# Memory input and output gains read later, and the small weights split ahead of the second megabyte of the second projection

### What does this kernel compute?

```python
mem_n = rms_norm(mem, mem_norm)
h = x
h = h + hybrid_mixer(rms_norm(h, mix_norm[l]), w_in[l], b_forget[l], w_alpha_up[l], ...)
h = h + memory_cross_attention(rms_norm(h, cross_norm[l]), mem_n, ...)
...
def hybrid_mixer(h, w_in, b_forget, w_alpha_up, b_alpha, fox_out_gain, gla_out_gain, w_out):
    fq, fk, fv, ff, gq, gk, gv, gg, ga = jnp.split(h @ w_in, offsets, axis=-1)   # ff: 8 columns, ga: 16
    fox = forgetting_attention(fq, fk, fv, ff + b_forget)
    fox = rms_norm(fox, fox_out_gain)
    log_a = log_sigmoid(ga @ w_alpha_up + b_alpha) / GLA_GATE_TAU
    gla = gla_chunked(gq, gk, gv, log_a)
    gla = rms_norm(gla, gla_out_gain) * silu(gg)
    return concatenate([fox, gla]) @ w_out
```

### What does the change do?

Four things are changed. VectorE takes all four slices of the first chunk, where GpSimd took the fourth. VectorE splits the small weights ahead of chunk 3 instead of behind it, and ahead of the copy of two constants. The memory input (1 MB), which ScalarE's queue issued after the fourth turn of the input, and the two output gains (256 KB each), which SP issued ahead of chunk 3, are issued by SP behind chunks 4 and 5, with signals of their own for the gains. The gains of the memory's norm and of the next one (512 KB each) are issued by ScalarE behind the eviction of `gg` instead of ahead of it.

```diff
--- before.py
+++ after.py
@@ -94,7 +94,7 @@
 DEPTH = {"fox": 3, "cross": 3, "diff": 4, "na": 3}
 SCORE_SCALE = {"mix": 64 ** -0.5, "cross": 128 ** -0.5, "diff": 64 ** -0.5, "na": 64 ** -0.5}
 SCALED = list(SCORE_SCALE)
-MIX_LOADS = 9
+MIX_LOADS = 7
 
 
 SUMS = ["mix_out", "cross_out", "ffn1_0", "diff_out", "ffn2_0", "ffn1_1", "na_out", "ffn2_1"]
@@ -335,6 +335,7 @@
         x_landed, const_landed, mixw_landed, mem_landed = (
             [sem(f"x_landed{i}") for i in range(4)], sem("const_landed"), sem("mixw_landed"), sem("mem_landed"))
         first_landed, first_hi, first_lo = [sem(f"first_landed{k}") for k in range(4)], sem("first_hi"), sem("first_lo")
+        gla_gain_landed, fox_gain_landed = sem("gla_gain_landed"), sem("fox_gain_landed")
         ident_landed, first_gain = sem("ident_landed"), sem("first_gain")
         router_landed, diffw_landed = sem("router_landed"), sem("diffw_landed")
         nab_landed, namask_landed = sem("nab_landed"), sem("namask_landed")
@@ -556,10 +557,13 @@
             sp.dma_start(w_alpha[0:16, :], a["w_alpha_up"][0]).then_inc(mixw_landed, 16)
             sp.dma_start(mixc, a["consts"][:, C_TRI:C_CAUSAL + 2 * P]).then_inc(mixw_landed, 16)
             sp.dma_start(mask_words[:, :], a["masks"]).then_inc(mixw_landed, 16)
-            sp.dma_start(fox_gain, row(a["fox_out_gain"][0], 512)).then_inc(mixw_landed, 16)
-            sp.dma_start(gla_gain, row(a["gla_out_gain"][0], 512)).then_inc(mixw_landed, 16)
             load(3, columns(w_in, 4, OFF["gqk"]))
-            for name in PROJ[2:6]:
+            projection("gv")
+            sp.wait_ge(turned, 4)
+            sp.dma_start(mem[:, :, :], a["mem"][0].rearrange("(t p) c -> p t c", p=P)).then_inc(mem_landed, 16)
+            sp.dma_start(gla_gain, row(a["gla_out_gain"][0], 512)).then_inc(gla_gain_landed, 16)
+            sp.dma_start(fox_gain, row(a["fox_out_gain"][0], 512)).then_inc(fox_gain_landed, 16)
+            for name in PROJ[3:6]:
                 projection(name)
             projection("xk")
             projection("xv")
@@ -1272,10 +1276,7 @@
                             weights(1)
                         for k in range(4):
                             if (half, t) == (0, 0):
-                                if k < 2:
-                                    pe.wait_ge(first_lo, k + 1)
-                                else:
-                                    pe.wait_ge(lo_v_done if k == 2 else lo_p_done, 1)
+                                pe.wait_ge(first_lo if k < 3 else lo_v_done, k + 1 if k < 3 else 1)
                             c = slice(512 * k, 512 * k + 512)
                             last = products(psum[:, t, :], x_hi[:, t, 4 * half + k, :], x_lo[:, t, 4 * half + k, :],
                                             w_hi[:, half, c], w_lo[:, half, c], half == 0 and k == 0, half == 1 and k == 3)
@@ -1834,14 +1835,13 @@
             split_through(1)
             take_turn("mix", 2)
             take_turn("mix", 3)
-            act.dma_start(mem[:, :, :], a["mem"][0].rearrange("(t p) c -> p t c", p=P)).then_inc(mem_landed, 16)
             split_through(2)
             for t in range(NT):
                 act.wait_ge(x_landed[t], 16)
                 act.wait_ge(x_landed[2 + t], 16)
                 square("mix", t, x[:, t, :])
+            take_projection("gg")
             load_gains(NORM_AT["mix"] + 2)
-            take_projection("gg")
             take_projection("gqk")
             take_q("gla", gqT)
             act.wait_ge(logits_in, 1)
@@ -2153,6 +2153,7 @@
             def take_fox(g):
 
                 dve.wait_ge(head_rstd, g + 1)
+                dve.wait_ge(fox_gain_landed, 16)
                 out_ = y[:, g, 0:512]
                 link(dve.tensor_tensor(out_.rearrange("p (h d) -> p h d", h=8),
                                        psum[:, 6 + g, :].rearrange("p (h d) -> p h d", h=8),
@@ -2428,10 +2429,10 @@
 
             def first_parts(ks):
                 for k in ks:
-                    dve.wait_ge(first_hi, k + 1)
+                    dve.wait_ge(first_hi if k < 3 else hi_done, k + 1 if k < 3 else 1)
                     c = slice(512 * k, 512 * k + 512)
                     dve.tensor_tensor(w_lo[:, 0, c], raw[:, 0, c], w_hi[:, 0, c].bitcast(F32),
-                                      ALU.subtract).then_inc(first_lo if k < 2 else lo_v_done, 1)
+                                      ALU.subtract).then_inc(first_lo if k < 3 else lo_v_done, 1)
 
             def first_input(i):
                 t, half = turn_part("mix", i)
@@ -2444,7 +2445,7 @@
             first_parts((0, 1))
             take_turn("mix", 0)
             first_input(1)
-            first_parts((2,))
+            first_parts((2, 3))
             take_turn("mix", 1)
             first_input(2)
             first_input(3)
@@ -2455,11 +2456,10 @@
             take_turn("mix", 2)
             take_turn("mix", 3)
             dve.wait_ge(const_landed, 16)
-            split_through(PROJ_CHUNK["gqk"] + 1)
-
+            split_through(PROJ_CHUNK["gqk"])
             dve.wait_ge(mixw_landed, 16 * MIX_LOADS)
+            split_small(w_small, w_small_parts)
             dve.tensor_copy(mixc_r, mixc[:, 0:2 * P])
-            split_small(w_small, w_small_parts)
             split_through(PROJ_CHUNK["gqk"] + 2)
             dve.wait_ge(logits_done, 1)
             dve.tensor_copy(smallT, psum[0:24, 4, 0:S]).then_inc(small_out, 1)
@@ -2843,9 +2843,7 @@
                 ahead[0] = base + 3 * groups + 1
 
             pool.memset(zeros[:, :], 0.0).then_inc(zeros_ready, 1)
-            pool.wait_ge(hi_done, 1)
-            pool.tensor_tensor(w_lo[:, 0, 1536:2048], raw[:, 0, 1536:2048], w_hi[:, 0, 1536:2048].bitcast(F32),
-                               ALU.subtract).then_inc(lo_p_done, 1)
+            pool.sem_inc(lo_p_done, 1)
             ahead[0] = 1
             split_through(2)
             pool.wait_ge(const_landed, 16)
@@ -2864,6 +2862,7 @@
             pool.sem_inc(gain_used, 1)
             split_through(PROJ_CHUNK["xv"] + 1)
 
+            pool.wait_ge(gla_gain_landed, 16)
             pool.wait_ge(gla_o_out, 1)
             for t in range(NT):
                 head_norm(y[:, t, 512:1024].rearrange("p (h d) -> p h d", h=4), fb[:, 0:512].rearrange("p (h d) -> p h d", h=4),
```

### Where does the old version spend its time?

One profiled execution on the slowest core, in us unless ns is written; L12 is line 12 of the kernel. 1 busy time (PEld: TensorE's weight loads), 2 busy tenths in 40 slices (PEclk: granted clock), 3 DMA queues, 4 the chain that ended last, 5 costly groups with the idle time before them and its releaser, 6 DMA issues.

```text
span 1587.4 us, 20907 instructions
## 1 busy us (share of the span) xinstructions
PE 1507.0 (95%) x7237; PEld 1226.2 (77%) x7237; DVE 903.3 (57%) x1030; ACT 805.5 (51%) x932; POOL 883.5 (56%) x439
## 2 busy tenths in 40 slices
PE   4989888999999989999998999999999999999998
PEld 3767777677877768888776788887888777878886
DVE  4364667997777763334757733346333575763333
ACT  4443444776767654444547544435444445654443
POOL 3354622679999965555533555556555552165553
PEclk8889998999999999999999999999999999999999
DMA  9533343999899966555542676556556563265540
GB/s 315 183 108 119 95 136 120 309 348 355 307 348 345 336 229 205 187 185 186 192 153 80 212 241 193 187 189 198 185 186 191 170 221 107 75 201 190 185 159 27
DMA packets 186984, 315.71 MB, mean 199 GB/s; under 512 B 14736, under 2 KB 105504, under 8 KB 186784
## 3 DMA queue, kind: packets, MB, share of 16 engines
q1 hardware_dynamic: 180960, 301.74, 57.2%
q10 hardware_dynamic: 5952, 13.00, 2.4%
HBM read 313.65 MB, written 1.05 MB: 198 GB/s over the span
## 4 chain that ended last, share of the span: by engine, by line
PE 82%; DVE 8%; issue 3%; ACT 2%; POOL 2%; SPq 1%; DMA 1%; DVEq 0%; POOLq 0%; ACTq 0%
PE psum L591 18%; PE psum L593 18%; PE psum L592 18%; PE psum L825 5%; PE psum L827 5%; PE psum L826 5%; DVE sb_w_lo L1982 3%; PE psum L964 2%; PE psum L966 1%; PE psum L965 1%; PE psum L799 1%; PE psum L1197 1%; ACT sb_w_hi L1531 1%; PE psum L1119 1%; PE psum L637 1%
## 5 line engine op out<-in xcount | busy, mean ns | idle before, releaser
L2764 POOL TENSOR_TENSOR sb_w_lo<-sb_raw,sb_w_hi 128x768 fp32r<-128x768 f32 (+1 forms) x273 | 775.5, 2851 | 564.4 <-ACT sb_w_hi L1531 564.2
L1982 DVE TENSOR_TENSOR sb_w_lo<-sb_raw,sb_w_hi 128x1280 fp32r<-128x1280 f32 (+1 forms) x283 | 510.8, 1809 | 338.7 <-ACT sb_w_hi L1531 337.7
L1531 ACT ACTIVATE sb_w_hi<-sb_raw 128x2048 fp32r<-128x2048 f32 x283 | 541.7, 1915 | 272.5 <-PE psum L593 129.7
L591 PE MATMUL psum<-sb_w_hi,sb_x_hi 128*128 128x512 f32 x1344 | 537.2, 400 | 8.3 <-DVE sb_x_lo L2009 5.1
L593 PE MATMUL psum<-sb_w_hi,sb_x_lo 128*128 128x512 f32 x1344 | 525.4, 391 | 0.0
L592 PE MATMUL psum<-sb_w_lo,sb_x_hi 128*128 128x512 f32 x1344 | 525.3, 391 | 0.0
L591 PEld LDWEIGHTS psum<-sb_w_hi,sb_x_hi 128*128 128x128 f32 x1344 | 253.5, 189 | 67.3 <-DVE sb_x_lo L2009 7.2
L593 PEld LDWEIGHTS psum<-sb_w_hi,sb_x_lo 128*128 128x128 f32 x1344 | 253.2, 188 | 54.7
L592 PEld LDWEIGHTS psum<-sb_w_lo,sb_x_hi 128*128 128x128 f32 x1344 | 253.9, 189 | 48.8
L825 PE MATMUL psum<-sb_w_hi,sb_h_r 128*128 128x512 f32 x348 | 136.3, 392 | 0.4
L827 PE MATMUL psum<-sb_w_hi,sb_h_r 128*128 128x512 f32 x348 | 135.5, 389 | 0.0
(11 more groups left out here) (322 smaller groups left out, 1384.5 us busy)
## 6 DMA issues: line engine op xcount, KB each, us to landing
sb_raw<-ffn_wg SPq DMA_DIRECT2D x88, 512.0 KB, 4.0
sb_raw<-ffn_wu SPq DMA_DIRECT2D x88, 512.0 KB, 5.0
sb_raw<-ffn_wd SPq DMA_DIRECT2D x88, 512.0 KB, 4.3
sb_raw<-w_expert_gate SPq DMA_DIRECT2D x64, 512.0 KB, 4.0
sb_raw<-w_expert_up SPq DMA_DIRECT2D x64, 512.0 KB, 5.0
sb_raw<-w_expert_down SPq DMA_DIRECT2D x64, 512.0 KB, 4.5
sb_raw<-diff_w_in SPq DMA_DIRECT2D x24, 512.0 KB, 4.5
sb_raw<-na_w_in SPq DMA_DIRECT2D x24, 512.0 KB, 4.5
```

Of the source, the lines that this page charges most:

```text
L591: pe.matmul(bank, xh, wh, start=first, stop=False)
L1531: act.activation(w_hi[:, n % SPLIT, :], raw[:, n % RAW, :], ACT.Copy).then_inc(hi_done, 1)
L1982: dve.tensor_tensor(w_lo[:, n % SPLIT, 0:lo_cut(n)], raw[:, n % RAW, 0:lo_cut(n)], w_hi[:, n % SPLIT, 0:lo_cut(n)].bitcast(F32), ALU.subtr ...
L2764: pool.tensor_tensor(w_lo[:, n % SPLIT, lo_cut(n):CHUNK], raw[:, n % RAW, lo_cut(n):CHUNK], w_hi[:, n % SPLIT, lo_cut(n):CHUNK].bitcast(F3 ...
```

### How long did it take before?

| | before |
|---|---|
| time, median of 3 (lowest, highest) | 1587.81 us (1587.02, 1588.29) |
| profiled execution: time / span | 1589.15 us / 1587.4 us |
| TensorE busy over the span | 1507.0 us (95%) |
| VectorE, ScalarE, GpSimd busy | 903.3, 805.5, 883.5 us |
| TensorE idle ahead of the small product (L1253) | 13.50 us, once |
| TensorE busy in 12.0 to 25.2 us | 12.21 of 13.20 us |
| TensorE busy in 25.2 to 38.7 us | 0.01 of 13.50 us |
| TensorE busy in 38.7 to 60.0 us | 20.23 of 21.30 us |
| moved by the DMA in those three stretches | 268, 382, 260 GB/s |

### Faster or slower?

Change in run time: -0.76%.

| | before | after |
|---|---|---|
| time, median (lowest to highest) | 1587.41 us (1586.45 to 1588.29, 4 runs) | 1574.8 us (1574.21 to 1577.46, 4 runs) |
| ratio, with its 95% interval | | 0.9924 [0.9907, 0.9941] |
| profiled execution: time / span | 1589.15 / 1587.4 us | 1574.51 / 1572.7 us |
| same kernel once more, beside other runs of before | 1586.68 us | 1576.27 us, 0.9935 [0.9923, 0.9947] |

The change is worth 12.6 us in the first comparison and 10.4 us in the second, where 15.5 us were forecast. The time lies inside the forecast range, 2.5 us above the likeliest value.

A forecast was written before the change was run, and what follows sets the result against it. In the first 80 us an unfed TensorE was taken to set the pace: 13.5 us idle - 0.5 staying + 2.5 clock = 15.5 us, so 1587.8 - 15.5 = 1572.3 us, range 1568.5 to 1579 us.

The forecast's parts named there:

- The main cause: After the first projection, about 25.2 us: TensorE's 13.50 us wait for the split small weights goes, 0.5 us of it staying.
- Both causes: Small weights stood behind late chunk 3 on VectorE, and 2.5 MB of other loads delayed chunk 3; the change removes both.
- Chunk 3: With the small loads some 1.6 MB at 382 GB/s: lands near 25 us, split by 30 us, before TensorE needs it.
- The clock: Granted clock 0.58 in the idle stretch and 0.82 in the next 21.3 us lost 3.8 us; 2.5 us expected back.
- the sum: Gain in the first 80 us: 13.5 us idle, less 0.5 us staying, plus 2.5 us of clock, 15.5 us.
- The slice: First chunk's further slice, taken by VectorE from GpSimd, falls in a VectorE gap of over 2 us and changes nothing.
- all behind it follows TensorE and moves up as a whole: Everything behind the early stage was to start earlier by the whole gain, 15.5 us.
- The way to the other side: Memory input and gains on the weights' queue hold chunks 6 and 7 back over 15 us: 1592 us; slower 0.02.

The follow-up runs named there:

- the second trace of the kernel before: Kernel before plus a useless 128x180 copy on VectorE ahead of its second subtraction of expert step 3; 1587.06 us beside 1586.68 us, ratio 0.9999.
- nudge: Changed kernel plus a useless 128x180 copy on ScalarE ahead of its second chunk of expert step 3; 1573.18 us beside 1586.41 us, ratio 0.9915.

### Why was the prediction right, and which step missed?

The forecast was 1572.3 us (1568.5 to 1579 us) from 1587.8 us, and the changed kernel took 1574.8 us.

**The main cause.** The gain comes from TensorE's one long idle stretch. Before, TensorE stood for 13.5 us between the first projection and the small product, because VectorE was held on chunk 3 (the second megabyte of the second projection's weights), which landed late. In the changed kernel the small product starts at 25.24 us, with no idle time ahead of it. The forecast said 13.5 us with 0.5 us of it staying; 0.29 us stayed, at the transposes of the logits.

**Both causes counted.** The forecast named the order on VectorE and the late landing of chunk 3. With VectorE's order alone the kernel won only 4.9 us of time (1581.53 us beside 1586.41 us), because TensorE then waited 2.4 us until the output gains, which the small weights' signal still counted, had landed and the split was made, and 3.9 us for a copy of VectorE behind the late chunks. With the transfers alone TensorE still waited 6.1 us, and the time fell by 1.8 us (1584.65 us beside 1586.41 us, an interval that holds no change). Together they gave 10.4 to 12.6 us. Part of the difference arises later, in the experts, where the kernel with the transfers alone lost 3.7 us. But early too each part won much less alone: at the first decay step, near 84 us, the order alone was 5.1 us ahead of the second trace of the kernel before, the transfers alone 4.9 us, and both together 14.8 and 15.7 us.

**Chunk 3.** Landing near 25 us and split by 30 us was forecast; it was rounded from 25.68 us, and GpSimd was done with it at 30.8 us, 0.8 us late, which cost no wait for weights.

**The clock.** 2.5 us were expected back. The small products followed each other at 0.21 us before (1.2 GHz) and at 0.11 us after (2.4 GHz), and the granted clock of 38.7 to 60 us went from 0.82 to 1.00. The first decay step, near 84 us, started 17.75 us earlier than before, where the sum said 15.5. But the clock of 0.82 was that execution's: a second trace of practically the same kernel had 0.92 there and was 2.93 us ahead at that step. Against this second trace the two traces of the changed kernel were 17.75 - 2.93 = 14.8 us and 18.62 - 2.93 = 15.7 us ahead. The sum for this stage, 15.5 us, was right within what executions differ by. How good its clock term of 2.5 us was, they don't tell closely: 13.2 us of idle time went, which leaves 1.6 and 2.5 us, and 4.5 us against the first trace of the kernel before.

**The slice.** The forecast said that a further slice of the first chunk on VectorE (the fourth; it wrote the third) changes nothing. No effect was seen: with that slice given back to GpSimd the changed kernel took 1576.4 us, and the changed kernel itself 1574.8 and 1576.27 us.

**The step that missed: all behind it follows TensorE and moves up as a whole.** In the mixture of experts, 300 us later, 3.65 us of the gain were given back. There VectorE and GpSimd subtract at the same moment and block each other, and whoever begins first takes 1.6 us while the other takes 3.0 us, chunk after chunk. From 290 us on VectorE is the slow one in both kernels. In the kernel before ScalarE handed over one chunk some 0.3 us late, VectorE was free by then, began 0.05 us ahead of GpSimd, and was the fast one from there on. In the changed kernel ScalarE was on time, GpSimd began 0.10 us ahead, and VectorE stayed slow. It then came late to an addition, TensorE waited 2.14 us where it had waited 0.63 us, and the granted clock was 0.58 in the next 4 us. A copy of 0.35 us put ahead of one chunk on ScalarE turned the order, the wait was 0.65 us again, and the time was 1573.18 us beside 1586.41 us. Why ScalarE was late in the one kernel and not in the other stays open. 15.5 - 3.65 = 11.9 us, which lies between the two measured differences of 12.6 and 10.4 us. The forecast had no term for such a loss; its 1572.3 us and the measured 1574.8 us are 2.5 us apart.

**The way to the other side.** The strongest way to a slower time that the forecast named was that the memory input and gains on the weights' queue hold up the weights of a later projection (chunks 6 and 7). The memory input did take 14.6 us to land, twice as long as before, but in 20 to 60 us TensorE waited for no weights.

### What carries over to other kernels?

When an engine is held at a wait in program order, ask two things of that wait: what behind it is ready already, and what makes it late. Mending one of the two here gave less than half of mending both. A gain won early is kept only where the later stages depend on nothing but their start: where two engines share a port and are released by one signal, a shift of 0.3 us in that signal can choose another lasting pattern, so follow the lead through the whole trace, instruction by instruction, and look in which of the two traces the pattern changes. And take a second trace of the kernel before, because a single one can be 2 to 3 us off the usual execution.

### What did the runs show of the hardware that was not expected?

- The pattern of who is slow at the shared port sustains itself. VectorE's 128x1408 subtraction had a median of 2987 and 2992 ns in the two kernels up to the chunk of the turn; for the eleven around and behind it the median was 2145 ns in the kernel before and 2986 ns in the changed one, with the same instructions.
- A wait of TensorE of 0.63 us left the granted clock at 1.00, and one of 2.14 us was followed by 0.58 over 4 us. With the fourth slice back on GpSimd, a wait of 2.12 us at the same place left it at 1.00.
- ScalarE started one chunk 0.37 us behind the signal that it waited for, in three kernels at the same place, where 0.02 to 0.08 us is usual in that stage; in the three kernels with moved transfers and no nudge such a start stood some 160 us further on.
- The copy of 128x256 constants on VectorE took 1.90 us beside GpSimd's subtraction in the kernel before, and 0.29 us in the changed kernel, where GpSimd was at a small step.
- The issue of the second small-weights transfer, 64 KB, kept the issuing engine for 5.35 us in the changed kernel, and that of a 4 KB bias, read to all partitions, for 3.25 us.
